# Attention stage of a two-block transformer layer: the value products of two steps placed together

### What is the reference?

```python
def one_row(args):
    q_row, rs, dr = args
    k_win, v_win = k_rows[:, :, col_idx], v_rows[:, :, col_idx]
    s_loc = einsum('bqhd,brqchd->bhqrc', q_row, k_win) * scale + bias
    s_ctx = einsum('bqhd,bkhd->bhqk', q_row, k_ctx) * scale
    p = softmax(concatenate([s_loc, s_ctx], axis=-1))
    return (einsum('bhqrc,brqchd->bqhd', p_loc, v_win)
            + einsum('bhqk,bkhd->bqhd', p_ctx, v_ctx))
mixed = (g_f * (y_four @ w_fo) + g_a * (y_attn @ w_ao)) @ w_o
```

### Which lines change?

The value products of steps i - 3 and i - 2 are issued together in odd steps, behind `tr(i - 1, 1)`, and even steps have none. In the loop of 31 steps this makes 15 steps with two `pv` and 16 without (steps 1, 2, 4, ... 30). Before, step 1 alone had none. There are three sets of `pt` instead of two, so `turned(i, x)` waits for `pv(i - 3)`. The outputs of even and odd steps lie side by side in ps3 (columns 0 to 127 and 128 to 255), and ACT evicts them in two copies at the head of every even step. After the loop `pv(30)` and `pv(31)` also stand together, behind the last `fo_piece` and ahead of `ao_high`. On ACT `y_hi` moves behind `turned(31, 1)`. The order of `turned` and `soft` on ACT and DVE within a step, and what `qk` waits for, stay.

```diff
-              for i, of in enumerate(((S_(14), S_(14) + 3584), (S_(0), S_(3))))]
+              for i, of in enumerate(((S_(14), S_(14) + 3584), (S_(0), S_(3)), (H_(0), H_(1))))]
...
-                t0, p_, V_ = r0 // 2, pt[i % 2], Vxs[half]
-                if i:
+                t0, p_, V_ = r0 // 2, pt[i % 3], Vxs[half]
+                if i == 0:
+                    empty(3, filled[3])
+                elif i % 2 == 0:
                     pe.wait_ge(S("o_free").at(i - 1))
-                else:
-                    empty(3, filled[3])
...
-                O = lambda x: psum[3][64 * x:64 * x + 64, 0:128]
+                O = lambda x: psum[3][64 * x:64 * x + 64, 128 * (i % 2):128 * (i % 2) + 128]
...
                 tr(i - 1, 1)
-                if i > 1:
+                if i % 2 and i > 1:
+                    pv(i - 3)
                     pv(i - 2)
...
             tr(NP - 1, 0)
-            pv(NP - 2)
             fo_piece(NP - 2)
             tr(NP - 1, 1)
             fo_piece(NP - 1)
+            pv(NP - 2)
+            pv(NP - 1)
             ao_high(0, (0, 1, 2))
-            pv(NP - 1)
...
             def turned(i, x):
-                if i > 1:
-                    act.wait_ge(S("o_full").at(i - 2))
+                if i > 2:
+                    act.wait_ge(S("o_full").at(i - 3))
...
             def o_out(i):
-                act.wait_ge(S("o_full").at(i), full_at(((1, "v"), 1)))
-                e.activation(ya[:, 2 * half + c, 128 * j:128 * j + 128], psum[3][:, 0:128], ACT.Copy).then_inc(
+                act.wait_ge(S("o_full").at(i + 1 - i % 2), full_at(((1, "v"), 1)))
+                e.activation(ya[:, 2 * half + c, 128 * j:128 * j + 128],
+                             psum[3][:, 128 * (i % 2):128 * (i % 2) + 128], ACT.Copy).then_inc(
...
             for i in range(1, NP):
-                if i > 2:
+                if i % 2 == 0 and i > 2:
+                    o_out(i - 4)
                     o_out(i - 3)
                 turned(i - 1, 0)
                 soft(i, 0)
...
-            y_hi(0)
+            o_out(NP - 4)
             o_out(NP - 3)
             fo_copy(14)
             turned(NP - 1, 0)
+            turned(NP - 1, 1)
+            y_hi(0)
             y_hi(1)
-            turned(NP - 1, 1)
+            fo_copy(15)
+            y_hi(2)
             o_out(NP - 2)
-            y_hi(2)
-            fo_copy(15)
             o_out(NP - 1)
             y_hi(3)
```

More of the change, by code:

```diff
@@ L2205, in turned @@
                 act.wait_ge(full_at(("tr", i, x), 1))
-                if i > 1:
-                    act.wait_ge(S("o_full").at(i - 2))
+                if i > 2:
+                    act.wait_ge(S("o_full").at(i - 3))
                 else:
                     act.wait_ge(S("heads").at((2, 1, 1)), full_at(((1, ("k", 1)), "T")), S("y_out").at(4), *gates_out())
-                o, ps = pt[i % 2][x], psum[2]
+                o, ps = pt[i % 3][x], psum[2]
                 c0 = 512 if x else 0
@@ L2239, in y_hi @@
             def y_hi(k):
-                act.wait_ge(S("o_free").at(NP - 1 if k == 3 else 8 * k + 7))
+                act.wait_ge(S("o_free").at(NP - 1 if k == 3 else 8 * k + 7), S("o_full").at(NP - 1 if k == 3 else NP - 3))
                 if k == 3:
@@ L3047, in turned @@
                 dve.wait_ge(full_at(("tr", i, 1), 0))
-                if i > 1:
-                    dve.wait_ge(S("o_full").at(i - 2))
-                else:
-                    dve.wait_ge(S("y_out").at(4), *gates_out())
-                e.tensor_copy(pt[i % 2][1][:, 0:512], psum[2][:, 0:512]).then_inc(*freed(("tr", i, 1)))
+                if i > 2:
+                    dve.wait_ge(S("o_full").at(i - 3))
+                else:
+                    dve.wait_ge(S("y_out").at(4), full_at(((1, "v"), 1)), *gates_out())
+                e.tensor_copy(pt[i % 3][1][:, 0:512], psum[2][:, 0:512]).then_inc(*freed(("tr", i, 1)))
             def fy_lo(k):
```

### What does the profiler show before the change?

How to read it: one execution, slowest core, us unless ns; L and a number is a source line. 1 busy time by engine, 2 the same in 40 slices (tenths; PEclk the granted TensorE clock), 3 DMA queues, 4 the chain that set the end, 5 groups by cost and what they waited for, 6 DMA issues and landing times.

```text
span 2549.1 us, 41956 instructions
## 1 busy us (share of the span) xinstructions
PE 2526.7 (99%) x16772; PEld 2133.1 (84%) x16772; DVE 1818.3 (71%) x2568; ACT 1218.8 (48%) x1894; POOL 213.7 (8%) x253
## 2 busy tenths in 40 slices
PE   8999999999999999999999999999999999999999
PEld 7888888887888888888988899788887888888887
DVE  7555554559999979797874356788668777778563
ACT  6454444645444444356443223677635555554331
POOL 2232222300000000032000000000000000000000
PEclk9999999999999999999999999999999999999999
DMA  5212111235777799963433323321652444497763
GB/s 161 76 46 75 58 59 35 82 118 177 258 238 251 261 372 336 343 239 110 165 106 104 132 82 125 120 77 40 252 172 94 148 144 166 140 354 258 250 222 134
DMA packets 294769, 419.24 MB, mean 164 GB/s; under 512 B 16432, under 2 KB 163376, under 8 KB 293936
## 3 DMA queue, kind: packets, MB, share of 16 engines
q1 hardware_dynamic: 280320, 364.66, 41.6%
q0 software_dynamic: 14256, 51.91, 5.9%
HBM read 321.08 MB, written 95.42 MB: 163 GB/s over the span
## 4 chain that ended last, share of the span: by engine, by line
PE 78%; DVE 2%; ACT 2%; issue 1%; DVEq 0%; ACTq 0%
PE ps L1066 23%; PE ps L999 7%; PE ps L997 7%; PE ps L1001 7%; PE ps L779 2%; PE ps L781 2%; PE ps L783 2%; PE ps L669 2%; PE ps L653 2%; PE ps L656 2%; PE ps L1198 2%; PE ps L1200 2%; PE ps L1199 2%; PE ps L1239 1%; PE ps L1261 1%; PE ps L1081 1%
## 5 line engine op out<-in xcount | busy, mean ns | idle before, releaser
L997 PE MATMUL ps<-Bh,Ah 128*128 128x512 f32 x896 | 349.6, 390 | 1.4 <-ACT vb L1903 1.4
L999 PE MATMUL ps<-Bh,Al 128*128 128x512 f32 x896 | 348.8, 389 | 1.5 <-DVE Al L2574 1.5
L1001 PE MATMUL ps<-Bl,Ah 128*128 128x512 f32 x640 | 249.0, 389 | 0.0
L1925 ACT ACTIVATE ftr_h<-ftr_r 128x1024 fp32r<-128x1024 f32 x112 | 118.6, 1059 | 239.4 <-DMA ftr_r<-b_scratch 239.0
L779 PE MATMUL ps<-Whi,Hh 128*128 128x256 f32 x736 | 212.0, 288 | 0.0
L1066 PE MATMUL ps<-ftr_h,wgt_h 128*128 128x512 f32 x848 | 210.1, 390 | 0.0
L1066 PE MATMUL ps<-ftr_h,wgt_l 128*128 128x512 f32 x848 | 209.4, 389 | 0.0
L1066 PE MATMUL ps<-ftr_l,wgt_h 128*128 128x512 f32 x848 | 209.4, 389 | 0.0
L781 PE MATMUL ps<-Wlo,Hh 128*128 128x256 f32 x736 | 208.1, 283 | 0.0
L783 PE MATMUL ps<-Whi,Hl 128*128 128x256 f32 x736 | 208.0, 283 | 0.0
L999 PEld LDWEIGHTS ps<-Bh,Al 128*128 128x128 f32 x896 | 168.2, 188 | 37.6 <-DVE Al L2574 2.4
(11 more groups left out here) (418 smaller groups left out, 5648.9 us busy)
## 6 DMA issues: line engine op xcount, KB each, us to landing
b_scratch<-qb SPq DMA_DIRECT2D x224, 256.0 KB, 3.0
wgt_r<-in_m_w SPq DMA_DIRECT2D x112, 512.0 KB, 4.4
ftr_r<-b_scratch SPq DMA_DIRECT2D x112, 512.0 KB, 6.3
pair<-in_m_w SPq DMA_DIRECT2D x128, 256.0 KB, 3.2
Wraw<-in_w_in SPq DMA_DIRECT2D x56, 512.0 KB, 4.2
mraw<-in_w_ada POOLq DMA_DIRECT2D x48, 512.0 KB, 4.2
mraw<-in_m_w1T POOLq DMA_DIRECT2D x32, 512.0 KB, 6.1
other<-in_m_w SPq DMA_DIRECT2D x32, 512.0 KB, 5.6
```

The lines of the kernel that those rows point to most:

```text
L997: e.matmul(o, h[:, k, :], Bh[x][:, k, :], start=first and k == 0, stop=False, skip_group_check=not first)
L999: e.matmul(o, l[:, k, :], Bh[x][:, k, :], start=False, stop=False, skip_group_check=not first)
L1001: i = e.matmul(o, h[:, k, :], Bl[x][:, k, :], start=False, stop=k == 3, skip_group_check=not first)
L1925: e.activation(ftr_h[p][:], ftr_r[p][:], ACT.Copy).then_inc(*S("a_hi").tick(2 * G))
```

### What were the times without the change?

| | |
|---|---|
| median of 3 executions | 2550.42 us (2550.31 to 2551.40) |
| profiled execution, its own time | 2550.93 us |
| its span | 2549.1 us |
| mean granted TensorE clock | 0.999 of full speed |
| PE busy in the whole span | 2526.7 us, 99% |
| DVE, ACT busy | 1818.3 us (71%), 1218.8 us (48%) |
| attention steps (first `qk` to last `pv`) | 1601.6 to 1802.8 us of the span |

### What happened to the run time?

Slower: a run takes 0.58% more time than it did.

The changed kernel takes 2564.43 us (median of 4, 2563.67 to 2565.48), the one before 2550.36 us beside it. The ratio is 1.0058, with a 95% interval of 1.0045 to 1.0070. It is slower by 14.1 us, 2565.2 were forecast.

The account below looks back on a forecast made before the run. PE was taken to bound the attention steps. Stalls 16.8 us, less joining 2.7, plus clock 0.75, gave 14.8 us more, forecast as 2565.2 us (+0.58%), range 2559 to 2570.

Parts of the forecast that it names:

- What bounds, and what covers: Attention steps: PE is busy 20.00 of 20.00 us; the 1.68 us value product alone covers the late ps1 release before `qk`.
- The stall: `qk` after even steps 2 to 30 waits for ps1: 8 x 1.07 + 7 x 1.17 = 16.8 us lost.
- Joining: Two value products back to back save 0.17 us of passages per pair, 2.7 us in 16 pairs.
- The clock of the first steps: Step 2 idles twice in a row like step 1; one clock fall of 1.5 us at half chance, 0.75 us.
- Odd steps, ACT, DVE, tail: Odd steps stay full, DVE 0.03 us late unseen by PE, ACT's chain unchanged, no wait in the tail.
- A: Rival at the new stalls: each drops TensorE's clock, 15 x 1.5 = 22.5 us more, 2587 us; chance 6%.
- B: Rival at `qk`'s wait for ps1: release not late, no stall, only joining's gain, 2547.7 us; chance 5%.
- C: Rival at the stalls before `qk`: half as long, +5.6 us, 2556 us; chance 6%.
- C's second ground: Within rival C, at `qk`: score matmuls of the first tile pass ahead, helping make the stall half as long.

### Why was the prediction right, and where it was not?

*What bounds, and what covers.* Right. PE was full, its value product stood over the release of ps1, and the experiments with the value products put back, with work put in and with work taken out all say so.

*The stall.* 1.07 and 1.17 us were taken, about 1.10 and 1.21 measured, as the 0.15 us from readout to `qk` seen in step 1 holds, and not the 0.12 I rounded to. The first one is 1.37 us (0.27 more): step 2 has no piece ahead of its second transposes, so ACT is still at head 0's second exponential when they end, and its copy starts 0.60 us behind the last of them instead of 0.31. 15 of them: 17.5 us for 16.8. The row that shows the very order was the right source, and its own number should have been used unchanged.

*Joining.* 0.16 us per pair for 0.17, 2.5 us for 2.7. That the passage from transposes to `qk` costs as much as that to `pv` was taken from a row of another product; no row after tells it alone, as `qk` always waits there.

*The clock of the first steps.* This term, 0.75 us at half chance, missed. I counted only a new fall in step 2 and took the fall of step 1 in the profile of before for fixed. It is not: the changed kernel's first profile has neither fall, its second has both, and the executions of before are themselves of both kinds (in the series with 14, nine at 1.000 and five at 0.999). In the traces it is none or one fall (1.6 us) before, and none or two (3.0 us) in the changed kernel. So the forecast met the median within 0.8 us partly by luck: the stall was 0.7 us too small, the joining 0.2 too large, and the clock term was added where the profiled pair has 1.6 us the other way. In that pair the stage grew by 13.3 us, not by 14.8.

*Odd steps, ACT, DVE, tail.* Right: PE waits nowhere but at `qk` behind step 1 and the even steps and for the copies of steps 1 and 2, and the tail shows no wait.

*The rivals.* A (the clock falls at every stall) is out: from 1620 on all windows are at 1.00 with PE idle 1.1 us in every 13. The Trainium skill's rule on short idle times, page "TensorE: Matmul & The Clock Gate", section "A second HAM failure mode: psum-queue depth-cycling", is not borne out by those lone stalls; by the two idle times in a row of the first steps it sometimes is. B and C are out by the 16 waits of 1.0 to 1.3 us. C's second ground, that score matmuls of the first tile pass ahead, was tried and gives only 0.1 us per stall even when allowed.

No version that was run and does the whole work beats the kernel before: the one with everything but the joining equals it, and the best of those with joined products is 10 us behind.

### What carries over to other kernels?

Before moving work in a full engine's queue, ask what it covers, not only what it costs: 2.5 us of passages were saved and 17.5 us of cover lost. With single-buffered tiles each step has a shortest length, here 5.4 to 5.9 us through DVE and ACT back to PE, or 5.1 to 5.4 with ACT's order swapped, and work that is spread evenly (6.0 us a step, of six blocks) fits over it where the same work in a 4.3 and a 7.6 us step does not. A place in the trace where the new order already exists, even once, prices the change better than a sum of durations.

### What did the hardware show?

Two tiles of half the rows in turns run at the same time: 0.108 us between starts in turns, 0.216 within one head, 18 us over 32 steps. A score tile that an exponential with a sum reads is free for PE only behind the readout of that sum: `qk` started 0.15 us behind its end after idling (1703.93 to 1704.08) and 0.05 behind it while busy with the other head (1721.64 to 1721.69).

Whether the clock falls behind two idle times of 0.9 and 1.1 us close together differs from one execution of the same program to the next: no fall, one or two, up to 3.4 us of clock. Why is open; no run changed the first steps alone. The two kernels with `qk` head by head give a hint. They have the idle time of 0.9 us but not the second one, and all their eight executions were at 1.000 with a spread of 0.7 us at most. A lone 1.1 us in every 13 us never brought the clock down.
